# Hybrid attention and S5 block on eight cores: tokens transposed by products with a diagonal, squares on two engines, x in 4 KB rows from two queues, parameters later

## The chip, the cores and the metric

The kernel runs on the 8 NeuronCores of one Trainium2 chip. Each core computes 64 of the 512 output rows, without exchange between the cores. The metric is the device time in microseconds of the slowest core. Time before: 277.11 us, the median of three runs (276.1 to 301.12 us).

## The reference

One decoder block on x (1, 512, 1024), float32: two parallel branches, gated together, then an MLP and a last norm.

```python
h = rmsnorm(x, g_mix)                      # x / sqrt(mean(x^2) + eps) * g
q, k, v, u, gate_a, gate_s = split(h @ w_in)
attn = diff_attention(q, k, v, rel_bias, lam, subln_g, lam_init)   # 8 heads, two softmax maps each
y = s5_ssm(u, a_re, a_im, log_dt, b_re, b_im, c_re, c_im, d)       # 32 groups, 64 complex states
z_val, z_gate = split(gelu(y) @ w_glu)
mixed = sigmoid(gate_a) * attn + sigmoid(gate_s) * z_val * sigmoid(z_gate)
x = x + mixed @ w_out
x = x + square(relu(rmsnorm(x, g_mlp) @ w1)) @ w2
return rmsnorm(x, g_final)
```

## The kernel before

**Tiling.** A core gets x shifted so that its own 64 rows are the last of 512, and the tokens before them are filled with zeros and masked. x lies in SBUF as four tiles of 128 tokens (`xh`, tile t holds tokens 128t to 128t+127). All weights come as units of 512 KB (128 partitions x 1024 floats); there are 124 of them and they are used in a fixed order. Units 0 to 35 go through a ring of eight places (`raw`); unit u may be issued when unit u-8 is used (`unit_used`). Later units go to places that become free on the way (`late`), up to eight in flight.

**SyncE's queue** is written out by hand: four tiles of x (L332), `cols` (L333), units 0 and 1 (L348), the eight parameter transfers of `load_params` (L341: relative bias, one-hot table, x_own twice, b, c, gsub, mask), and then the units, with a late unit (L379) behind each of units 8 to 16. Behind unit 14 it waits until `frow` has been written to memory and loads the first bias. `gsub` and `mask` are one row of memory each, read once for each of the 128 partitions. ScalarE's queue issues the SSM rates and the lambdas (L476), and later the write of `frow` (640 KB), behind unit 5's evacuation.

**The front.** GpSimd builds the identity; TensorE keeps itself busy with 40 transposes of it. For each tile of x ScalarE squares and sums (L482) and takes the root (L486), VectorE takes the reciprocal (L763) and scales the tile (L765), TensorE transposes it in eight pieces (L1173). When the last tile is turned, ScalarE and VectorE copy the eight banks to `hT`, scaled by g_mix (L505, L769), and TensorE starts the units: u units (L1188, L1191: units 0, 3, 6, 9) and query units (L1213).

**Heads.** For each of eight heads h: keys (L1244, eight products of 128x512), a key and two gate units, scores (L1257), and the turn of the weights with `combine` (L1269). SSM work is put between them. In head 0 stands `turn_lam(0)` (L1294, sixteen transposes of the table lam_t), which waits for `lam_built`. After the heads come the products z (L1157 to L1159), the values, the output projection and the MLP. SyncE may load places of `xh` only when z is half or wholly done (L374, L376).

**VectorE's order.** Its instructions run in the order of the code: arguments of the SSM (L731 to L758), the scaling of x, the copies to hT, coefficients, frow, b and c (L821 to L839), the scaling of gsub (L843, which waits for gsub_in), the tables in seven doublings (`grow_tables`, L889 to L907), lam_built, the window powers (L874 to L937), then `pre(0)` (L852) and `post(0)`, which makes `combine` for L1269. The lines around L843:

```python
        dve.wait_ge(gsub_in, 16)
        TS(gsub[:, :], gsub[:, :], (1.0 - LAM_INIT) * 0.5, None, ALU.mult).then_inc(gsub_ready, 1)
```

## Time and profile before

| | us |
|---|---|
| median of three runs | 277.11 |
| the profiled execution | 276.51 |
| its span, first to last instruction on the slowest core | 274.6 |
| span of the eight cores | 268.1 to 274.6 |
| TensorE busy | 258.5 (94%) |
| VectorE busy | 122.0 (44%) |
| ScalarE busy | 64.9 (24%) |
| GpSimd busy | 28.2 (10%) |

The kernel reads 70.83 MB from memory, 261 GB/s over the span. The profile counts f32 products as two instructions. A busy TensorE is one with instructions in flight, not one at its peak; the granted clock (1.00 is 2.4 GHz, 0.50 is 1.2 GHz) stands beside it. The shares are means over stages with different limits, so the rows further down go by stretch.

### The profile page before, as it was taken

How to read it: one execution, taken by the hardware profiler on the slowest of the kernel's cores; microseconds unless marked ns; L12 is line 12 of the kernel's file. 1: busy time of each engine (PE TensorE's matmuls, PEld its weight loads, DVE VectorE, ACT ScalarE, POOL GpSimd, SP SyncE). 2: the span in 40 equal slices, each digit the busy share in tenths (PEclk: the TensorE clock that was granted, in tenths of full speed). 3: DMA queues.
4: the chain of work that ended last, by engine and by line, in shares of the span. 5: the costliest groups of instructions: out<-in, count | busy, mean ns of one | idle time of the engine just before them, and what ended most of it. 6: DMA issues, size and time to landing. Idle time of an engine off the chain costs nothing.

```text
span 274.6 us, 4146 instructions; the slowest of 8 cores (268.1 to 274.6 us)
## 1 busy us (share of the span) xinstructions
PE 258.5 (94%) x1610; PEld 144.4 (53%) x1610; DVE 122.0 (44%) x306; ACT 64.9 (24%) x133; POOL 28.2 (10%) x35
## 2 busy tenths in 40 slices
PE   7687899999999999999999999999899999999972
PEld 7542244445668465455464568789456565433210
DVE  0667999980200898898946531111212122200001
ACT  4872000142721112342064331121221110000002
POOL 7000000001001101034607000000000000000000
PEclk9999599999999999999999999999999999999999
DMA  5998999859996347685779999924999999999991
GB/s 117 345 166 181 339 336 338 281 142 300 295 318 242 115 155 202 178 295 195 239 207 326 314 335 329 355 88 128 288 323 330 323 356 347 340 302 328 325 323 44
DMA packets 22347, 72.02 MB, mean 262 GB/s; under 512 B 3096, under 2 KB 3352, under 8 KB 22328
## 3 DMA queue, kind: packets, MB, share of 16 engines
q1 hardware_dynamic: 21696, 70.82, 80.9%
q10 hardware_dynamic: 632, 0.94, 1.5%
q8 instruction: 13, 0.21, 0.3%
q14 instruction: 6, 0.05, 0.1%
HBM read 70.83 MB, written 0.92 MB: 261 GB/s over the span
## 4 chain that ended last, share of the span: by engine, by line
PE 57%; DMA 34%; SPq 6%; issue 1%; ACT 1%; DVE 0%
PE ps L1244 20%; PE ps L1213 10%; DMA raw<-units 7%; PE ps L1188 6%; DMA late_bbd<-units 5%; DMA late_whi<-units 5%; DMA late_zt<-units 5%; DMA late_pk<-units 5%; DMA late_free<-units 5%; DMA late_lam<-units 4%; PE ps L1257 3%; PE ps L1157 3%; PE ps L1159 3%; PE ps L1158 3%; PE ps L1191 3%; PE ps L1269 3%
## 5 line engine op out<-in xcount | busy, mean ns | idle before, releaser
L1244 PE MATMUL ps<-hT,raw 128*128 128x512 f32 x128 | 56.3, 593 | 0.0
L1244 PEld LDWEIGHTS ps<-hT,raw 128*128 128x128 f32 x128 | 24.2, 190 | 30.5 <-issue 30.5
L1213 PE MATMUL ps<-raw,hT 128*64 128x256 f32 x192 | 24.7, 397 | 2.6 <-DMA raw<-units 2.6
L449 POOL TENSOR_TENSOR bias<-bias,mask 128x512 f32<-128x512 f32 x8 | 11.8, 1476 | 122.7 <-DMA bias<-frow_dram 122.7
L1188 PE MATMUL ps<-raw,hT 128*128 128x512 f32 x48 | 21.7, 601 | 0.0
L1213 PEld LDWEIGHTS ps<-raw,hT 128*64 128x64 f32 x192 | 12.8, 140 | 11.6 <-issue 3.2
L852 DVE CUSTOM_DVE_ANT_0 Pm<-ps,bias 128x512 f32<-128x512 f32 x8 | 5.5, 685 | 27.3 <-PE ps L1257 27.3
L511 ACT ACTIVATE tmp<-ps 128x256 f32<-128x256 f32 x12 | 4.5, 386 | 49.4 <-PE ps L1213 45.4
L1188 PEld LDWEIGHTS ps<-raw,hT 128*128 128x128 f32 x48 | 8.8, 190 | 13.6 <-issue 12.8
L1134 DVE SCALAR_TENSOR_TENSOR fr<-ps,x_rs 128x256 f32<-128x256 f32 x8 | 3.4, 425 | 23.8 <-PE ps L1222 23.8
L1145 DVE TENSOR_TENSOR result<-ps,gfin 128x512 f32<-128x512 f32 x1 | 0.7, 692 | 29.8 <-ACT x_sq L702 29.8
L540 ACT ACTIVATE kT<-ps 128x512 f32<-128x512 f32 x8 | 4.8, 598 | 36.5 <-PE ps L1244 36.5
L1157 PE MATMUL ps<-wT_hi,xh_hi 128*128 128x512 f32 x32 | 13.0, 406 | 0.0
L1159 PE MATMUL ps<-wT_hi,xh_lo 128*128 128x512 f32 x32 | 12.5, 390 | 0.0
L1158 PE MATMUL ps<-wT_lo,xh_hi 128*128 128x512 f32 x32 | 12.5, 389 | 0.0
L1097 DVE TENSOR_SCALAR ZT<-ps,cols 128x512 f32<-128x512 f32 x4 | 3.0, 750 | 20.2 <-PE ps L1159 20.2
L544 ACT ACTIVATE Pm<-Pm,mx 128x512 f32<-128x512 f32 x8 | 5.8, 720 | 25.4 <-DVE mx L856 25.4
L461 POOL TENSOR_TENSOR xh_lo<-xh,xh_hi 128x1024 fp32r<-128x1024 f32 x4 | 11.3, 2834 | 0.0
L1164 PE MATMUL ps<-ident 128*128 128x128 f32 x56 | 9.2, 337 | 1.8 <-POOL ident L436 1.8
L1269 PEld LDWEIGHTS ps<-combine,Pm 128*128 128x128 f32 x64 | 8.3, 191 | 3.7 <-issue 3.1
L1164 PEld LDWEIGHTS ps<-ident 128*128 128x128 f32 x56 | 8.6, 180 | 2.6 <-POOL ident L436 1.8
L1191 PE MATMUL ps<-raw,hT 128*64 128x512 f32 x32 | 9.4, 715 | 0.4 <-DMA raw<-units 0.3
(301 smaller groups left out, 405.6 us busy)
## 6 DMA issues: line engine op xcount, KB each, us to landing
raw<-units SPq DMA_DIRECT2D x36, 512.0 KB, 10.2
late_free<-units SPq DMA_DIRECT2D x26, 512.0 KB, 12.5
late_raw<-units SPq DMA_DIRECT2D x16, 512.0 KB, 11.5
late_lam<-units SPq DMA_DIRECT2D x8, 512.0 KB, 10.3
late_xh<-units SPq DMA_DIRECT2D x8, 512.0 KB, 9.5
xh<-x SPq DMA_DIRECT2D x4, 512.0 KB, 8.3
bias<-frow_dram SPq DMA_DIRECT2D x32, 64.0 KB, 3.1
late_e<-units SPq DMA_DIRECT2D x4, 512.0 KB, 9.3
```

The source lines that it names most:

```text
L449: nc.gpsimd.tensor_tensor(bias[:, h % 2, :], bias[:, h % 2, :], mask[:, :], ALU.add).then_inc(bias_masked, 1)
L461: TT(xh_lo[:, :, t, :], xh[:, :, t, :], xh_hi[:, t, :].bitcast(F32).rearrange("p (h c) -> p h c", h=2), ALU.subtract).then_inc(xh_lo_done, 1)
L1157: MM(dst, a_hi, b_hi, start=start, stop=False)
L1158: MM(dst, a_hi, b_lo, start=False, stop=False)
L1159: return MM(dst, a_lo, b_hi, start=False, stop=stop)
L1164: nc.tensor.transpose(ps[:, 1, 0:P], ident[:, :], ident[:, :])
L1188: mm = MM(ps[:, B_SSM + t, :], hT[:, k, WIN * t - OWN:WIN * t + OWN], w_in, start=(k == 0), stop=(k == KT - 1))
L1191: MM(ps[OWN * e:OWN * e + OWN, B_SSM, :], hT[:, k, first:first + OWN], w_in, start=(k == 0), stop=(k == KT - 1), tile_position=(0, OWN * e))
L1213: mm = MM(ps[OWN * e:OWN * e + OWN, group_bank(g), 0:256].rearrange("p (n v) -> p n v", v=P), rows[:, k, :], columns[:, :, e, :], start=(i ...
L1244: mm = MM(ps[:, B_K, :], raw_of(u)[:, c], hT[:, k, :], start=(k == 0), stop=(k == KT - 1))
L1257: MM(ps[:, B_ATT, :], q_diag[:, h, :], kT[:, :], start=True, stop=True).then_inc(score_ready, 1)
L1269: mm = MM(turned_w(h)[:, t, :], Pm[:, P * t:P * t + P], combine[:, :], start=True, stop=True)
```

## The change

x is laid out with whole rows of 4 KB and comes from two queues: tiles 0 and 2 from SyncE's, tiles 1 and 3 from ScalarE's, where rates, cols and lambdas are put between and behind them. ScalarE squares tiles 0 and 2, VectorE tiles 1 and 3 (a multiply with a sum, behind its SSM arguments). VectorE no longer scales x ahead of the transposes: it multiplies the identity by the reciprocal roots into `diag`, and TensorE makes a product of the x tile with diag in place of each transpose. x itself is scaled later, in place, between the window powers and pre(0), and ScalarE's split of x waits for that. The products of the lambdas move behind the diagonals. The parameters are spread: relative bias and one-hot behind unit 1, b and c behind unit 3, mask and gsub behind unit 11, x_own behind unit 22.

The rest of the diff, left out here, turns every place of a unit into two halves of 512 columns (the four late places in `xh` are now strided: two halves in neighbouring token rows), with the same indices changed in the products. VectorE's wait before `grow_tables` now counts both squares' semaphores.

```diff
@@ -151,7 +151,7 @@
     mask = sb("mask", [P, SEQ])
 
     hT = sb("hT", [P, KT, SEQ])
-    xh = sb("xh", [P, 2, TOK, D_MODEL // 2])
+    xh = sb("xh", [P, TOK, D_MODEL])
     bias = sb("bias", [P, 2, SEQ])
     Pm = sb("Pm", [P, SEQ])
     kT = sb("kT", [P, SEQ])
...
@@ -200,6 +201,8 @@
     b_nat = sb("b_nat", [P, 2, PAIRS, SSM_GROUP], offset=at["u_sb"] + 2048)
     bt = sb("bt", [P, 4, PAIRS, SSM_GROUP], offset=at["u_sb"] + 4096)
     c_nat = sb("c_nat", [P, 2, PAIRS, SSM_GROUP], offset=at["u_own"])
+    junk2 = sb("junk2", [P, 1024], offset=at["wT"] + 4096)
+    diag = sb("diag", [P, TOK, P], offset=at["kT"])
     em = sb("em", [P, 2, 1024], offset=at["lam_T"] + 8192)
     em2 = sb("em2", [P, 2, 1024], offset=at["wT"])
     lamv = sb("lamv", [P, 2, 2, HEAD_DIM], offset=at["lam_T"])
...
@@ -328,17 +331,24 @@
 
     @block.sync
     def _(sp):
-        for t in range(TOK):
-            sp.dma_start(xh[:, :, t, :], x[P * t:P * t + P, :].rearrange("p (h c) -> p h c", h=2)).then_inc(x_in[t], 16)
-        sp.dma_start(cols[:, :], cols_of).then_inc(cols_in, 16)
-
-        def load_params():
-            for src, dst, done in ((rel_bias, rb[:, :], rel_in), (onehot, oneh[:, :], rel_in),
-                                   (x[SEQ - OWN:, 0:512], x_own[0:OWN, :], x_own_in), (x[SEQ - OWN:, 512:], x_own[OWN:P, :], x_own_in),
-                                   (ssm_bc[:, 0:2], b_nat[:, :, :, :], bc_in), (ssm_bc[:, 2:4], c_nat[:, :, :, :], bc_in),
-                                   (bass.AP(sub_gain.tensor, 0, [[0, P], [1, V_DIM]]), gsub[:, :], gsub_in),
-                                   (bass.AP(key_mask.tensor, 0, [[0, P], [1, SEQ]]), mask[:, :], mask_in)):
-                sp.dma_start(dst, src).then_inc(done, 16)
+        for t in (0, 2):
+            sp.dma_start(xh[:, t, :], x[P * t:P * t + P, :]).then_inc(x_in[t], 16)
+
+        def load_rows():
+            for src, dst in ((rel_bias, rb[:, :]), (onehot, oneh[:, :])):
+                sp.dma_start(dst, src).then_inc(rel_in, 16)
+
+        def load_bc():
+            sp.dma_start(b_nat[:, :, :, :], ssm_bc[:, 0:2]).then_inc(bc_in, 16)
+            sp.dma_start(c_nat[:, :, :, :], ssm_bc[:, 2:4]).then_inc(bc_in, 16)
+
+        def load_masks():
+            sp.dma_start(mask[:, :], bass.AP(key_mask.tensor, 0, [[0, P], [1, SEQ]])).then_inc(mask_in, 16)
+            sp.dma_start(gsub[:, :], bass.AP(sub_gain.tensor, 0, [[0, P], [1, V_DIM]])).then_inc(gsub_in, 16)
+
+        def load_x_own():
+            for e in range(2):
+                sp.dma_start(x_own[OWN * e:OWN * e + OWN, :], x[SEQ - OWN:, 512 * e:512 * e + 512]).then_inc(x_own_in, 16)
 
         def load_unit(u):
             n = u - U_LATE
...
@@ -391,7 +406,13 @@
         for u in range(U_LATE):
             load_unit(u)
             if u == 1:
-                load_params()
+                load_rows()
+            if u == 3:
+                load_bc()
+            if u == 11:
+                load_masks()
+            if u == K_UNIT[3] + 1:
+                load_x_own()
             if u == K_UNIT[0] + 2:
                 load_bias(0)
             if u == K_UNIT[1] + 2:
...
@@ -470,7 +491,10 @@
     def _(act):
         COPY = ACT.Identity
 
-        for src, dst, done in ((ssm_rates, prm[:, 0:3, :], rates_in),
+        for src, dst, done in ((x[P:2 * P, :], xh[:, 1, :], x_in[1]),
+                               (ssm_rates, prm[:, 0:3, :], rates_in),
+                               (x[3 * P:4 * P, :], xh[:, 3, :], x_in[3]),
+                               (cols_of, cols[:, :], cols_in),
                                (bass.AP(lambdas.tensor, 0, [[0, P], [1, 4 * HEAD_DIM]]),
                                 lamv[:, :, :, :].rearrange("p a b d -> p (a b d)"), lam_in)):
             act.dma_start(dst, src).then_inc(done, 16)
...
@@ -478,11 +502,14 @@
         def square_x(t):
             act.wait_ge(x_in[t], 16)
             if t:
-                act.wait_ge(x_squared, t)
-            nc.scalar.activation(junk[:, :].rearrange("p (h c) -> p h c", h=2), xh[:, :, t, :], ACT.Square, accum_out=ms[:, 0, t:t + 1]).then_inc(x_squared, 1)
+                act.wait_ge(x_squared, 1)
+            nc.scalar.activation(junk[:, :], xh[:, t, :], ACT.Square, accum_out=ms[:, 0, t:t + 1]).then_inc(x_squared, 1)
 
         def root_x(t):
-            act.wait_ge(x_squared, t + 1)
+            if t % 2:
+                act.wait_ge(x_squared_dve, t // 2 + 1)
+            else:
+                act.wait_ge(x_squared, t // 2 + 1)
             nc.scalar.activation(ms[:, 1, t:t + 1], ms[:, 0, t:t + 1], ACT.Sqrt, bias=eps_t[:, :],
                                  scale=1.0 / D_MODEL).then_inc(x_rt, 1)
 
...
@@ -495,9 +522,10 @@
         nc.scalar.activation(prm[:, 4, :], prm[:, 3, :], ACT.Exp).then_inc(prep_act, 1)
 
         nc.scalar.activation(own_ms[:, 3:4], eps_t[:, :], ACT.Sqrt).then_inc(table_loaded, 1)
-        for t in range(TOK):
+        for t in (0, 2):
             square_x(t)
             root_x(t)
+            root_x(t + 1)
 
         act.wait_ge(cols_in, 16)
         for k in range(0, KT, 2):
...
@@ -560,7 +588,8 @@
 
         def split_xh(t):
             act.wait_ge(drive_mm, 2)
-            nc.scalar.activation(xh_hi[:, t, :].rearrange("p (h c) -> p h c", h=2), xh[:, :, t, :], COPY).then_inc(xh_hi_done, 1)
+            act.wait_ge(x_scaled, t + 1)
+            nc.scalar.activation(xh_hi[:, t, :], xh[:, t, :], COPY).then_inc(xh_hi_done, 1)
 
         def set_decay():
 
...
@@ -731,13 +760,7 @@
         TT(row(A_DT), row(A_RE), row(DT), ALU.mult).then_inc(args_ready, 1)
         TH = LOG_DT
         link(TT(row(TH), row(A_IM), row(DT), ALU.mult))
-        dve.wait_ge(lam_in, 16)
-        for j in range(2):
-            link(TT(lamv[:, j, 0, :], lamv[:, j, 0, :], lamv[:, j, 1, :], ALU.mult))
-        settle()
-        for j in range(2):
-            nc.vector.tensor_reduce(nlam[:, j:j + 1], lamv[:, j, 0, :], mybir.AxisListType.X, ALU.add).then_inc(lam_dots, 1)
-
+        settle()
 
         BIG = 1.5 * 2.0 ** 23
         C1 = 6.28125
...
@@ -758,11 +781,33 @@
         STT(out=row(ABS), in0=row(RED), scalar=-1.0, in1=row(RED), op0=ALU.mult, op1=ALU.max).then_inc(args_ready, 1)
 
 
-        for t in range(TOK):
+        def square_x(t):
+            dve.wait_ge(x_in[t], 16)
+            if t > 1:
+                dve.wait_ge(x_squared_dve, 1)
+            nc.vector.tensor_tensor_reduce(out=junk2[:, :], in0=xh[:, t, :], in1=xh[:, t, :], scale=1.0, scalar=0.0,
+                                           op0=ALU.mult, op1=ALU.add, accum_out=ms[:, 0, t:t + 1]).then_inc(x_squared_dve, 1)
+
+        def diag_rstd(t):
             dve.wait_ge(x_rt, t + 1)
             nc.vector.reciprocal(rstd[:, t:t + 1], ms[:, 1, t:t + 1]).then_inc(x_rstd, 1)
             dve.wait_ge(x_rstd, t + 1)
-            TS(xh[:, :, t, :], xh[:, :, t, :], rstd[:, t:t + 1], None, ALU.mult).then_inc(x_scaled, 1)
+            if t == 0:
+                dve.wait_ge(ident_set, 2)
+            TS(diag[:, t, :], ident[:, :], rstd[:, t:t + 1], None, ALU.mult).then_inc(x_diag, 1)
+
+        square_x(1)
+        diag_rstd(0)
+        diag_rstd(1)
+        square_x(3)
+        diag_rstd(2)
+        diag_rstd(3)
+        dve.wait_ge(lam_in, 16)
+        for j in range(2):
+            link(TT(lamv[:, j, 0, :], lamv[:, j, 0, :], lamv[:, j, 1, :], ALU.mult))
+        settle()
+        for j in range(2):
+            nc.vector.tensor_reduce(nlam[:, j:j + 1], lamv[:, j, 0, :], mybir.AxisListType.X, ALU.add).then_inc(lam_dots, 1)
         dve.wait_ge(cols_in, 16)
         for k in range(1, KT, 2):
             dve.wait_ge(turned, k + 1)
...
@@ -938,6 +984,9 @@
             settle()
 
         weigh_windows()
+        dve.wait_ge(turned, KT)
+        for t in range(TOK):
+            TS(xh[:, t, :], xh[:, t, :], rstd[:, t:t + 1], None, ALU.mult).then_inc(x_scaled, 1)
         pre(0)
         post(0)
 
...
@@ -1168,9 +1217,9 @@
 
 
         for t in range(TOK):
-            pe.wait_ge(x_scaled, t + 1)
+            pe.wait_ge(x_diag, t + 1)
             for k in range(KT):
-                mm = nc.tensor.transpose(ps[:, turn_bank(k), P * t:P * t + P], xh[:, k // 4, t, P * (k % 4):P * (k % 4) + P], ident[:, :])
+                mm = MM(ps[:, turn_bank(k), P * t:P * t + P], xh[:, t, P * k:P * k + P], diag[:, t, :], start=True, stop=True)
                 if t == TOK - 1:
                     mm.then_inc(turned, 1)
 
```

## Rows read from the trace of the kernel before

**Rows 1.** Table of cores: span, mean granted clock; then one die's median.
```profile
core 1: 268.1 us, clock 0.997
...
core 7: 274.6 us, clock 0.985
...
die 1 (median of its cores): 270.7 us, clock 0.987
```

**Rows 2.** Chain of waits of core 7: start us, duration us, what.
```profile
30.60 3.68 PE ps L1191 x8
...
41.52 1.72 PE ps L1191 x8
...
70.05 1.90 PE ps L1294 x16
71.94 0.86 PE ps L1257 x2
72.80 6.87 PE ps L1244 x16
79.67 0.84 PE ps L1269 x8
...
191.44 13.74 DMA late_bbd<-units
```

**Rows 3.** Waits of SyncE's queue, core 7: total us, times, longest us.
```profile
SPq L376 <- PE ps L1159: 10.0, 1, 10.0
```

**Rows 4.** Windows of core 7: busy us of each engine, granted clock, DMA, GB/s.
```profile
26.00:28.00 2.00, 0.00 (x0) 0.00 (x0) 1.97 (x7) 0.00 (x0) 0.00 (x0) 0.86 0.92 310
28.00:30.00 2.00, 1.64 (x8) 0.76 (x8) 1.81 (x7) 0.00 (x0) 0.00 (x0) 0.50 0.99 301
...
34.00:36.00 2.00, 2.00 (x6) 0.88 (x5) 1.93 (x16) 0.00 (x0) 0.00 (x0) 0.93 0.97 354
```

**Rows 5.** Timeline of core 7: start us, us, engine, line, operation, idle before.
```profile
9.89 0.75 DVE L765 TENSOR_SCALAR xh<-xh,rstd 128x1024 f32<-128x1024 f32 x1
...
10.69 1.09 PE L1173 MATMUL ps<-ident,xh 128*128 128x128 f32 x8 [1.79 <-DVE xh L765]
...
15.44 2.42 ACT L505 ACTIVATE hT<-ps,cols 128x512 f32<-128x512 f32 x4 [1.47 <-PE ps L1173]
...
28.36 1.97 PE L1213 MATMUL ps<-raw,hT 128*64 128x256 f32 x8 [2.62 <-DMA raw<-units]
...
57.80 1.22 DVE L904 TENSOR_TENSOR lam_t<-em 128x1024 f32<-128x1024 f32 x1
```

**Rows 6.** Timeline of core 1, VectorE and TensorE.
```profile
30.82 0.23 DVE L843 TENSOR_SCALAR gsub<-gsub 128x128 f32<-128x128 f32 x1
...
58.28 1.22 DVE L904 TENSOR_TENSOR lam_t<-em 128x1024 f32<-128x1024 f32 x1
...
64.45 1.97 PE L1294 MATMUL ps<-ident,lam_t 128*128 128x128 f32 x16
```

**Rows 7.** Timelines of VectorE: first core 4, then core 0.
```profile
58.21 2.29 DVE L904 TENSOR_TENSOR lam_t<-em 128x1024 f32<-128x1024 f32 x1
...
32.13 0.23 DVE L843 TENSOR_SCALAR gsub<-gsub 128x128 f32<-128x128 f32 x1
```

**Rows 8.** Timelines of SyncE's queue: first row core 7, the others core 1.
```profile
11.41 0.67 SPq L341 DMA_DIRECT2D mask<-key_mask  x1
...
11.63 0.66 SPq L341 DMA_DIRECT2D mask<-key_mask  x1
...
34.15 0.33 SPq L348 DMA_DIRECT2D raw<-units  x1
```

**Rows 9.** Issue to landing, us last: mask core 7; mask, unit 11 of core 1.
```profile
mask<-key_mask SPq DMA_DIRECT2D x1, 256.0 KB, 15.3
...
mask<-key_mask SPq DMA_DIRECT2D x1, 256.0 KB, 9.6
...
raw<-units SPq DMA_DIRECT2D x1, 512.0 KB, 9.6
```

More of the change, by code:

```diff
@@ L178, in late_places @@
         t = sb(f"late_{name}", [P, places, 1024], offset=offset)
-        return [t[:, i, :] for i in range(places)]
-    free_p, bbd_p, bbT_p, bb_p, decay_p, e1_p, lam_p, cbd_p, raw_p, qd_p, pk_p, xh_p, xhi_p, whi_p, zt_p = (
+        return [t[:, i, :].rearrange("p (h c) -> p h c", h=2) for i in range(places)]
+    free_p, bbd_p, bbT_p, bb_p, decay_p, e1_p, lam_p, cbd_p, raw_p, qd_p, pk_p, xhi_p, whi_p, zt_p = (
         late_places(name, places, at[first] + skip) for name, first, skip, places in
@@ L184, in build @@
          ("e1", "E1", 0, 2), ("lam", "lam_t", 0, 4), ("cbd", "cbd", 0, 1), ("raw", "raw", 0, RING), ("qd", "q_diag", 0, 1),
-         ("pk", "Pm", 0, 1), ("xh", "xh", 0, 4), ("xhi", "lam_T", 8192, 2), ("whi", "u_sb", 0, 2), ("zt", "hT", 0, 4)))
+         ("pk", "Pm", 0, 1), ("xhi", "lam_T", 8192, 2), ("whi", "u_sb", 0, 2), ("zt", "hT", 0, 4)))
     raw_p = raw_p[U_LATE % RING:] + raw_p[:U_LATE % RING]
+    xh_p = [xh[:, 2 * (j % 2):2 * (j % 2) + 2, 512 * (j // 2):512 * (j // 2) + 512] for j in range(4)]
     late = (free_p + bbd_p + bbT_p + bb_p + decay_p + raw_p[0:2] + e1_p + raw_p[2:3] + lam_p + cbd_p + raw_p[3:]
@@ L378, in load_unit @@
                 sp.wait_ge(unit_used, U_OUT)
-            sp.dma_start(late[place], units[u]).then_inc(late_in[n % LATE_FLIGHTS], 16)
+            dst, src = late[place], units[u]
+            if place in range(L_XH, L_XHI):
+                src = src.rearrange("p (h c) -> p h c", h=2)
+            else:
+                dst = dst.rearrange("p h c -> p (h c)")
+            sp.dma_start(dst, src).then_inc(late_in[n % LATE_FLIGHTS], 16)
         def load_bias(h):
@@ L908, in grow_tables @@
             settle()
-        dve.wait_ge(x_squared, TOK)
+        dve.wait_ge(x_squared, TOK // 2)
+        dve.wait_ge(x_squared_dve, TOK // 2)
         dve.wait_ge(tables_seeded, 6)
@@ L1208, in own_unit @@
                 k = 2 * i + k2
-                columns = raw_of(u)[:, 512 * k2:512 * k2 + 512].rearrange("p (n e v) -> p n e v", e=2, v=P)
+                columns = raw_of(u)[:, k2, :].rearrange("p (n e v) -> p n e v", e=2, v=P)
                 if ready is not None:
@@ L1242, in keys @@
             for k in range(KT):
-                c = slice(P * k, P * k + P)
-                mm = MM(ps[:, B_K, :], raw_of(u)[:, c], hT[:, k, :], start=(k == 0), stop=(k == KT - 1))
+                c = slice(P * (k % 4), P * (k % 4) + P)
+                mm = MM(ps[:, B_K, :], raw_of(u)[:, k // 4, c], hT[:, k, :], start=(k == 0), stop=(k == KT - 1))
             mm.then_inc(unit_used, 1)
@@ L1367, in values @@
                     mm = MM(o_part(n)[OWN * e:OWN * e + OWN, :], ZT[:, k, OWN * h:OWN * h + OWN],
-                            raw_of(U_WV + h)[:, P * k:P * k + P], start=(k == 0), stop=(k == KT - 1),
+                            raw_of(U_WV + h)[:, k // 4, P * (k % 4):P * (k % 4) + P], start=(k == 0), stop=(k == KT - 1),
                             tile_position=(0, OWN * e))
@@ L1383, in row_unit @@
             for e in range(2):
-                mm = MM(ps[OWN * e:OWN * e + OWN, B_MLP, :], rows[:, k, :], raw_of(u)[:, 512 * e:512 * e + 512],
+                mm = MM(ps[OWN * e:OWN * e + OWN, B_MLP, :], rows[:, k, :], raw_of(u)[:, e, :],
                         start=False, stop=stop, tile_position=(0, OWN * e), skip_group_check=True)
```

13 lines of the change are left out of this document (7 added, 6 removed).

## The prediction

> **What bounds the kernel now.** I read the table of cores first. The time is that of the slowest core, core 7 with 274.6 us, and it stands alone: core 1 has 268.1 us, the median of its own die is 270.7 us [rows 1]. Then the chain of waits of core 7, in order of time [rows 2]. Of its 228 pieces I show seven. Up to 30.6 us it follows transfers; from there to about 187 us it is TensorE without a gap; from 191 us it is one stream of weight units to the end, started when the products at L1159 set free their places, for which SyncE had waited 10.0 us [rows 2, 3]. So the last stretch begins when TensorE is done, and whatever delays TensorE before it delays the end by as much. From the start of the first table transposes (L1294, 70.05 us) to the end core 7 needs 204.5 us; core 1 needs 268.1 - 64.5 = 203.6 us [rows 1, 2, 6]. I therefore forecast one moment, the start of L1294, and add 204.5 us.
>
> What sets core 7 apart lies ahead of that moment. Its windows show the granted clock at 0.50 (1.2 GHz) from 28 to 34 us, after TensorE had stood idle for 2.62 us, until 28.36 us, waiting for a weight unit [rows 4, 5]. At the low clock eight products of L1191 take 3.68 us; the next time they take 1.72 us [rows 2]. Core 1 has no such stall and reaches L1294 5.6 us sooner. The cause stands in the landings: the key mask, issued at 11.4 us with the units behind it in the same queue, was 15.3 us on its way on core 7 and 9.6 us on core 1 [rows 8, 9]. That is the part the change could win: 5.6 us on core 7, and never more than 274.6 - 270.7 = 3.9 us of the time before another core is the slowest.
>
> VectorE is the second chain. It starts the tables (L889) right behind `TS(gsub...)` at L843, which waits for gsub_in, and ends them with L904 at 57.80 + 1.22 = 59.02 us; TensorE asks for lam_built at 70.05 us [rows 2, 5]. Cover on core 7: 11.0 us. On core 1 the tables end at 58.28 + 1.22 = 59.50 us for a TensorE that comes at 64.45 us: 5.0 us [rows 6].
>
> **The change, part by part.**
>
> *Parameters later.* gsub is now issued behind unit 11, which waits until unit 3 is used. On core 1 unit 11 is issued at 34.15 us; the mask follows, 0.66 us of issue, and then gsub, at about 35.2 us [rows 8]. But L843 did not move: VectorE comes to it at 30.8 us [rows 6], waits there, and behind it stand all tables, the window powers, the new scaling of x and pre(0). This wait did not exist.
> When does gsub land? SyncE's queue is worked off in order. Unit 11 lands on core 1 at 34.15 + 9.6 = 43.75 us [rows 8, 9], far behind its issue, since the stream is behind. In the last stretch, with eight units in flight, a unit takes 13.74 us, so 1.7 us per 512 KB [rows 2]. Out of the stream ahead of unit 11 go the mask (256 KB), gsub (64 KB) and x_own (2 x 128 KB), 576 KB, so 1.9 us. The start of the stream (below) gives 0 to 3 us, I take 1.4. Unit 11 lands at 40.5 us. Mask and gsub behind it are 320 KB: 1.1 us at the stream's rate, and up to 5.5 us more if they go as on core 7, where the mask landed at 11.41 + 15.3 = 26.7 us and on core 1 at 11.63 + 9.6 = 21.2 us [rows 8, 9]. The write of frow, which ScalarE issues soon after unit 5, shares the engines with them. I take 2.0 us, near the low end because core 7 is the one that stands alone, and keep 1.1 and 6.6. gsub lands at 42.5 us.
> From L843 to the end of L904 VectorE needs 59.50 - 30.82 = 28.7 us [rows 6]: 71.2 us. GpSimd's bias sums now fall inside the tables; on core 4 such a meeting made L904 2.29 instead of 1.22 us [rows 6, 7], so 1.1 us for one (0 and 2.1 are the bounds): 72.3 us on core 1. Core 0 reaches L843 at 32.13 us instead of 30.82 [rows 6, 7], 1.3 us later, and I give the slowest core the same: 73.6 us.
>
> *Stall removed at the front.* With mask, gsub and x_own out of the way units 2 and 3 land before they are needed, and core 7 would come to L1294 at 64.5 us like core 1. It would wait there for lam_built another 9 us. The gain is swallowed whole, and on all eight cores, since each has only about 5 us of cover.
>
> *The clock.* TensorE is idle some 7 to 9 us ahead of L1294. After 2.6 us of idle the clock fell to 0.50 and it was back for nearly all of 34 to 36 us, 5.9 us after work had come back [rows 4, 5]; half of that is lost: 3.0 us. I take 3.0 again (bounds 1.5 and 5).
> The Trainium skill ("TensorE: Matmul & The Clock Gate", Part 4) says that PE-mode transposes do not count as busy for the clock. The first work after the stall is sixteen transposes, 1.90 us at full clock; by that rule the clock would rise that much later and the time would be about 2 us longer than the sum says. No row here shows a recovery on transposes.
>
> *Transposes become products with a diagonal.* L1173 takes 1.09 us for eight [rows 5]. An f32 product is two instructions: four of 64 columns take 0.84 us (L1269), eight of 512 columns 6.87 us (L1244) [rows 2]. One of 128 columns lies between 0.21 and 0.86 us; weights plus a quarter of 0.86 speak for 0.21, so 32 cost 6.9 us instead of 4.4. *x arrives in 4 KB rows from two queues; ScalarE and VectorE share the squares; no scaling ahead of the transposes.* Before, L1173 starts at 10.69 us, held up tile by tile by the arrival of x [rows 5]. The second queue brings tiles earlier, but the rates now stand behind 512 KB in ScalarE's queue, and two Exp, VectorE's argument steps and the Sqrt table stand behind the rates. I put the first diagonal at about 10 us, so the products end at about 17 us; the last tile's first one is done at 15.5 us, where the copies to hT began before (15.44) [rows 5]. I cost this at nothing; the queue hides it, because unit 11 is held up by the stream and not by unit 3: it would land at 40.5 us also if unit 3 were used 3 us later. At 0.43 us per product the front would end 7 us later and that cover would be gone: unit 11 issued at 41, landed at 44 us, plus 3.5 us for the time.
> The Trainium skill ("DMA: Bandwidth & Descriptors", Rules for kernel authors) says that spreading DMAs over several issuing queues adds no bandwidth, as all use the same engines. By it the allowance of 1.4 us for the start would be nothing and the time 1.4 us longer.
>
> *Scaling of x moved.* Four of 0.75 us (L765) [rows 5] now stand between the window powers and pre(0): 3.0 us. With L904 ended at 73.6, the powers at about 76 and the scaling at 79, pre(0) and the exponentials give `combine` at about 82.5; TensorE wants it (L1269) after L1294, L1257 and L1244, at 73.6 + 1.9 + 0.9 + 6.9 + 3.0 = 86.3 us [rows 2]. Hidden by 4 us; without that cover it would cost up to 3. b and c get two units more ahead of them and lose x_own: they land before 21.2 + 3.4 - 0.9 = 23.7 us, ahead of the work in front of L843. x_own is asked for only among the products at L1157, the mask with the first bias row.
>
> **Sum.** L1294 starts at 73.6 instead of 70.05 us: +3.6. Clock: +3.0. Span 274.6 + 6.6 = 281.2 us. The profiled execution took 276.5 us, 1.9 more than its span of 274.6, and the median of the runs is 277.1: 283.1 to 283.7 us. I say 283.5 us.
>
> **Rivals.**
> *Even.* gsub lands at 38 to 39.5 us, because the stream has less ahead than I think. Then the tables end at about 68.5 us, TensorE idles 4 us, the clock still falls: 276.5 - 1.5 + 3.0 = 278 us. It decides if gsub lands before about 39 us. For it: how fast x comes in its new form no row shows, and 0 to 3 us hang on it. Against: even the full 3 us and the 1.9 us leave unit 11 at 38.9 us and gsub behind it. Chance 0.22.
> *Faster.* The tables never bind and core 7's stall is simply gone: 276.5 - 3.9 = 272.6 us, or down to 271. For it: the stall is real, and its cause is moved. It needs lam_built by 65 us, so gsub by 36, one microsecond after its issue and ahead of the unit that stands before it in the queue. Chance 0.05.
> *Slow broadcast.* The mask behaves as on core 7 on some core, or the products cost double: 4 us more, 287 to 288 us. For it: core 7's row; the slowest core counts. Chance 0.15.
> My forecast has 0.58, its own range is 279.5 to 287.
>
> **How the numbers follow.** 278 to 288 us leaves out the faster case and the tails. The limit of 2%, about what can be told from no change, lies at 282.7 us. Of my forecast's chance 0.42 lie above it, 0.16 below. Slower: 0.42 + 0.14 = 0.56; faster: 0.05; within 2%: 0.39.
>
> **What would show it.** In the profile after: VectorE idle ahead of L843 for 9 to 13 us with DMA gsub as releaser; no idle time of TensorE ahead of units 2 and 3 on any core; idle time of 5 to 9 us ahead of L1294, released by VectorE, on all eight cores, with a clock of 0.5 behind it. Spans of the cores would lie within 3 us of each other, near 280. I am wrong if VectorE's wait is under 7 us, or if the products of the front take over 10 us.

## The result, and the profile after

The kernel after takes 293.35 us, the median of four runs (290.95 to 293.73), against 276.61 us for the kernel before on the same chip: ratio 1.060, 95% interval 1.052 to 1.0675. The range had ended at 288. The profiled execution took 293.73 us with a span of 291.9 us on core 6. In this text core 6 stands for the kernel after, as core 7 did for the kernel before.

The table of cores after: all eight have become slow, where before one stood alone [rows 1].

```profile
core 3: 290.7 us, clock 0.952
core 4: 284.0 us, clock 0.976
...
core 6: 291.9 us, clock 0.954
...
die 0 (median of its cores): 286.4 us, clock 0.961
die 1 (median of its cores): 288.7 us, clock 0.962
```

The list of waits of core 6 (total us, times, longest us) holds four that the kernel before did not have in this size:

```profile
DVE gsub L888 <- DMA gsub<-sub_gain: 12.3, 1, 12.3
...
DVE prm L760 <- ACT prm L520: 10.7, 1, 10.7
...
PE ps L1343 <- DVEq L960: 9.4, 1, 9.4
...
PE ps L1222 <- DVE diag L797: 6.8, 1, 6.8
```

L888 is the old L843, L1343 the old L1294, L1222 the old L1173. The first and third are the forecast wait on gsub and what follows from it. The second and fourth are a late front. The chain of waits of core 6 (start us, duration us, what) ties them into one line:

```profile
1.20 9.27 DMA prm<-ssm_rates
10.50 0.22 ACT prm L520
...
11.19 1.28 ACT L524
...
14.28 0.30 DVE diag L797
14.62 9.23 PE ps L1222 x64
...
35.83 5.36 PE ps L1237 x12
41.20 0.33 SPq L358
...
42.05 8.03 DMA gsub<-sub_gain
...
78.70 2.21 DVE lam_t L949
81.01 3.67 PE ps L1343 x16
84.69 1.71 PE ps L1306 x2
86.39 7.09 PE ps L1293 x16
```

Read it from the top. The rates, 24 KB, land 9.3 us after their issue; the exponentials and the table of the square root (1.28 us) follow, so the first diagonal is made at 14.3 us. The 32 products take 9.2 us. Unit 3's products end at 41.2 us, and only then SyncE may issue unit 11, the mask and gsub. gsub lands at 50.1 us, the tables end at 80.9, and TensorE starts L1343 at 81.0 us, where the kernel before was at 70.05 us [rows 2]. Over the eight cores L1343 starts at 77.9 to 83.4 us after 6.9 to 10.7 us of idle time, and VectorE waits 10.8 to 14.6 us for gsub. On each of them the products with the diagonals start 4.1 to 4.2 us after the rates have landed (at 9.1 to 10.7 us), so the rates set the start of the front everywhere.

Windows of core 6 (the columns are those of [rows 4]) give the clock and the stream:

```profile
10.00:12.00 2.00, 0.00 (x0) 0.00 (x0) 1.08 (x7) 1.24 (x3) 0.00 (x0) 0.91 0.99 349
12.00:18.00 6.00, 3.38 (x16) 3.38 (x17) 4.27 (x15) 3.82 (x10) 0.00 (x0) 0.50 1.01 177
...
28.00:30.00 2.00, 2.00 (x6) 0.85 (x5) 1.72 (x15) 0.98 (x2) 0.00 (x0) 1.00 0.06 23
30.00:32.00 2.00, 2.00 (x7) 0.45 (x5) 1.07 (x7) 0.00 (x0) 0.00 (x0) 1.00 0.00 0
...
80.00:82.00 2.00, 0.99 (x5) 0.99 (x6) 1.75 (x7) 0.00 (x0) 0.00 (x0) 0.50 1.00 408
...
84.00:86.00 2.00, 2.00 (x6) 1.15 (x5) 1.87 (x3) 1.73 (x3) 0.00 (x0) 0.50 0.04 8
86.00:88.00 2.00, 2.00 (x5) 0.91 (x4) 0.85 (x3) 1.27 (x3) 0.00 (x0) 0.82 0.00 0
160.00:170.00 10.00, 10.00 (x34) 4.74 (x34) 4.46 (x5) 1.97 (x5) 3.29 (x2) 0.87 0.98 336
170.00:180.00 10.00, 10.00 (x78) 6.52 (x78) 3.22 (x10) 2.95 (x7) 0.00 (x0) 0.84 0.74 264
```

From 28 to 32 us the DMA engines do almost nothing: the eight places of the ring hold units that TensorE is not done with, and unit 8 is issued at 31.1 us. Some microseconds ahead of unit 11 the stream is not behind, it is stopped. From 12 to 18 us the clock is at 0.50 (1.2 GHz), behind the 6.8 us that TensorE waited for the first diagonal; it is at 0.50 again from 80 to 86 us. Between 160 and 180 us core 6 gets 0.84 to 0.87; core 7 gets 0.88 and 0.84 there, and the other six cores 1.00. The landings on core 6 (issue to landing, us last), for unit 11, the mask and gsub:

```profile
raw<-units SPq DMA_DIRECT2D x1, 512.0 KB, 4.5
...
mask<-key_mask SPq DMA_DIRECT2D x1, 256.0 KB, 6.7
...
gsub<-sub_gain SPq DMA_DIRECT2D x1, 64.0 KB, 8.0
```

The first four experiments ran on one chip whose cores 4 to 7 had a lower granted clock in nearly all executions of every kernel, so of those only cores 0 to 3 are read.

### The profile page after: what moved, and what is told of

Read it like the earlier page. It is cut to its first block, busy times and chain, and to the rows that moved or that the text cites. A ratio compares the mean times of both kernels' runs of the same rounds, so it can differ in the third digit from the quotient of the medians.

```text
span 291.9 us, 4219 instructions; the slowest of 8 cores (284.0 to 291.9 us)
## 1 busy us (share of the span) xinstructions
PE 264.8 (91%) x1642; PEld 151.6 (52%) x1642; DVE 122.4 (42%) x314; ACT 62.7 (21%) x129; POOL 27.6 (9%) x35
## 4 chain that ended last, share of the span: by engine, by line
PE 52%; DMA 32%; DVE 11%; SPq 2%; ACT 2%; issue 1%; ACTq 0%; DVEq 0%
PE ps L1293 17%; PE ps L1262 8%; DMA late_bbd<-units 5%; DMA late_zt<-units 5%; DMA late_free<-units 5%; DMA late_whi<-units 4%; DMA late_pk<-units 4%; DMA late_lam<-units 4%; PE ps L1237 4%; PE ps L1306 3%; DMA prm<-ssm_rates 3%; PE ps L1222 3%; DMA gsub<-sub_gain 3%; PE ps L1206 3%; PE ps L1208 2%; PE ps L1207 2%
## 5 line engine op out<-in xcount | busy, mean ns | idle before, releaser
L1293 PE MATMUL ps<-hT,raw 128*128 128x512 f32 x128 | 57.2, 600 | 0.0
L1293 PEld LDWEIGHTS ps<-hT,raw 128*128 128x128 f32 x128 | 24.7, 193 | 31.5 <-issue 31.5
L1262 PE MATMUL ps<-raw,hT 128*64 128x256 f32 x192 | 24.0, 391 | 0.0
L470 POOL TENSOR_TENSOR bias<-bias,mask 128x512 f32<-128x512 f32 x8 | 11.2, 1397 | 135.0 <-DMA bias<-frow_dram 135.0
L1237 PEld LDWEIGHTS ps<-raw,hT 128*128 128x128 f32 x48 | 8.8, 190 | 12.8 <-issue 12.0
L1222 PE MATMUL ps<-diag,xh 128*128 128x128 f32 x64 | 9.2, 316 | 6.8 <-DVE diag L797 6.8
L1343 PE MATMUL ps<-ident,lam_t 128*128 128x128 f32 x32 | 5.6, 349 | 9.4 <-DVEq L960 9.4
L1194 DVE TENSOR_TENSOR result<-ps,gfin 128x512 f32<-128x512 f32 x1 | 0.7, 690 | 30.8 <-ACT x_sq L731 30.8
L1183 DVE SCALAR_TENSOR_TENSOR fr<-ps,x_rs 128x256 f32<-128x256 f32 x8 | 3.4, 424 | 23.8 <-PE ps L1271 23.8
L1222 PEld LDWEIGHTS ps<-diag,xh 128*128 128x128 f32 x64 | 9.0, 231 | 7.0 <-DVE diag L797 7.0
L1207 PE MATMUL ps<-wT_lo,xh_hi 128*128 128x512 f32 x32 | 12.4, 389 | 0.0
## 6 DMA issues: line engine op xcount, KB each, us to landing
xh<-units SPq DMA_DIRECT2D x8, 512.0 KB, 10.5
late_xhi<-units SPq DMA_DIRECT2D x4, 512.0 KB, 11.1
```

The costliest lines, as they stand in the source:

```text
L470: nc.gpsimd.tensor_tensor(bias[:, h % 2, :], bias[:, h % 2, :], mask[:, :], ALU.add).then_inc(bias_masked, 1)
L1207: MM(dst, a_hi, b_lo, start=False, stop=False)
L1222: mm = MM(ps[:, turn_bank(k), P * t:P * t + P], xh[:, t, P * k:P * k + P], diag[:, t, :], start=True, stop=True)
L1237: mm = MM(ps[:, B_SSM + t, :], hT[:, k, WIN * t - OWN:WIN * t + OWN], w_in, start=(k == 0), stop=(k == KT - 1))
L1262: mm = MM(ps[OWN * e:OWN * e + OWN, group_bank(g), 0:256].rearrange("p (n v) -> p n v", v=P), rows[:, k, :], columns[:, :, e, :], start=(i ...
L1293: mm = MM(ps[:, B_K, :], raw_of(u)[:, k // 4, c], hT[:, k, :], start=(k == 0), stop=(k == KT - 1))
```

## The experiments

e1 to e4 are compared by the mean span of cores 0 to 3 over all executions. The kernel before has 270.0 us there (270.1 and 270.2 us on the chips of e5 to e12), and the kernel after 287.2 us on the chip of the result. Their times, set by cores 6 and 7, are 289.54 us for the kernel before, 296.24 (e1), 295.98 (e2), 291.92 (e3) and 296.21 (e4); what was expected of e1 to e4 is held against moments and spans instead. e5 to e12 are compared by the ratio of their time to that of the kernel before on the same chip, with its 95% interval.

**e1, gsub early.** The kernel after with one line moved:

```diff
         def load_bc():
             sp.dma_start(b_nat[:, :, :, :], ssm_bc[:, 0:2]).then_inc(bc_in, 16)
             sp.dma_start(c_nat[:, :, :, :], ssm_bc[:, 2:4]).then_inc(bc_in, 16)
+            sp.dma_start(gsub[:, :], bass.AP(sub_gain.tensor, 0, [[0, P], [1, V_DIM]])).then_inc(gsub_in, 16)
         def load_masks():
-            sp.dma_start(gsub[:, :], ...).then_inc(gsub_in, 16)
```

> The changed kernel with one transfer put back: gsub is loaded right behind b and c (behind unit 3) instead of behind the mask at unit 11; mask and x_own stay late. Theory (the wait for gsub holds the tables, and the tables hold TensorE): VectorE's wait ahead of the gsub line goes from 12.3 us to nothing, the tables end near 67 us, TensorE comes to the first table transposes at 71 to 72 us and finds them ready, the clock does not fall there; that takes 9.4 us of idle and 2.9 us of low clock off: 279 to 282 us, what is left over the kernel before being the late front. Rival (the loss lies in the front and the rest of the change, and the wait merely fills time that would be lost anyway): above 288 us.

Cores 0 to 3: 276.4 us. VectorE no longer waits at L888 (37.3 to 38.4 us), and L1343 starts at 71.0 to 72.0 us without idle time, as expected. So moving 64 KB back takes 10.8 of 17.2 us away, and 6.4 us stay.

**e2, rates first.** ScalarE issues ssm_rates ahead of x1:

```diff
-        for src, dst, done in ((x[P:2 * P, :], xh[:, 1, :], x_in[1]),
-                               (ssm_rates, prm[:, 0:3, :], rates_in),
+        for src, dst, done in ((ssm_rates, prm[:, 0:3, :], rates_in),
+                               (x[P:2 * P, :], xh[:, 1, :], x_in[1]),
```

> The changed kernel with the SSM rates issued ahead of x tile 1 on ScalarE's queue, nothing else. Theory (the rates land at 10.5 us behind 512 KB, and Exp, the arguments and the Sqrt table wait for them): the rates land at about 2.5 us, the first diagonal comes at 11 us instead of 14.3, units start 3 to 4 us earlier, so gsub is issued 3 to 4 us earlier, and as the stream is ahead of its units, lands that much earlier too: 289 to 290 us. Rival (the stream sets when gsub lands, as the prediction had it): gsub lands where it did, within 1 us, and the time is 293.

Cores 0 to 3: 282.4 us. The products start at 11.0 to 12.2 us instead of 13.3 to 14.9, the first unit's at 19.1 to 20.2 instead of 23.2 to 25.0, and L1343 at 73.8 to 77.7 us, still after 6.5 to 10.1 us of idle time. VectorE has gsub at 44.0 to 47.9 us, before at 48.1 to 53.6, so the rival, that the stream sets its landing, falls. The late rates account for 4.8 us even while the wait on gsub stands: the ring of eight couples the two. The rates did not land at 2.5 us as expected, but at 4.4 to 7.0 us. They come 0.2 us behind SyncE's first tile of x on each of the eight cores, as in e3 and in all later kernels that load whole tiles with the rates first (one core of e9 has 0.7 us, one of e10 0.3). In the kernel after, where the rates are second in their queue, they land 0.2 to 0.3 us behind SyncE's second tile on seven cores and 0.9 us on one. In the kernel before they land 4.8 to 6.1 us ahead of the first tile.

**e3, both edits.**

> Both: gsub behind b and c, rates first. Theory: no wait at the tables, front 3 to 4 us earlier than in the changed kernel but still some 4 us later than in the kernel before, since 32 products replace 32 transposes; TensorE is at the table transposes at 67 to 68 us on all cores, against 64.5 on seven cores and 70 on one before: 274 to 277 us, even with the kernel before or a little under it. Rival (the moved scaling of x or the squares on VectorE cost something later): over 280.

Cores 0 to 3: 272.7 us, so 14.5 of the 17.2 us are gone; e1's 10.8 and e2's 4.8 nearly add up. L1343 starts at 66.8 to 68.6 us, as expected. The products now start 1.7 us after tile 1 has landed (at 9.0 to 10.8 us), on all eight cores: in VectorE's order `square_x(1)` stands ahead of the first diagonal, and tile 1 is second in ScalarE's queue. The rates are no longer what the front waits for.

**e4, the kernel before with gsub late.** All else as before; gsub alone is issued behind unit 11.

```diff
-        (bass.AP(sub_gain.tensor, 0, [[0, P], [1, V_DIM]]), gsub[:, :], gsub_in),
...
+            if u == 11:
+                sp.dma_start(gsub[:, :], bass.AP(sub_gain.tensor, 0, [[0, P], [1, V_DIM]])).then_inc(gsub_in, 16)
```

> The kernel before with one transfer moved: gsub alone is loaded behind unit 11, all else as it was. Theory: here the front is early and the stream late, so the landing is set by the stream: unit 11 landed at 42 to 45 us and gsub comes just behind it, VectorE waits 12 to 15 us, the tables end at 73 to 75 us, TensorE idles some 9 us and the clock falls: 281 to 285 us, which is what the prediction gave the whole change. Rival (a small transfer overtakes the units, or VectorE has slack enough): 277 us.

Cores 0 to 3: 284.1 us, 14.1 more than before. Here the front is on time (first unit's products at 16.6 to 18.7 us), and still gsub lands late. The timelines of core 1, VectorE, then TensorE:

```profile
44.99 0.23 DVE L844 TENSOR_SCALAR gsub<-gsub 128x128 f32<-128x128 f32 x1 [13.90 <-DMA gsub<-sub_gain]
...
75.90 3.67 PE L1295 MATMUL ps<-ident,lam_t 128*128 128x128 f32 x16 [11.08 <-DVEq L915]
```

Unit 11, issued at 34.45 us, landed 8.7 us later, at 43.15 us; gsub landed 1.8 us behind it. On cores 0, 2 and 3 it came at 47.3 to 49.6 us. VectorE waits 13.9 to 18.9 us on the four cores, more than the 12 to 15 expected. The place of one 64 KB transfer costs 14.1 us in the kernel before, where the whole change costs 17.2 us; in the changed kernel (e1) it is 10.8 us, so the two losses overlap.

**e5, the kernel before with the change's order of parameters, gsub kept early** (b, c and gsub behind unit 3, the mask behind unit 11, x_own behind unit 22).

> The kernel before with the parameters spread as in the change, but gsub kept ahead of VectorE's need: b, c and gsub behind unit 3, mask behind unit 11, x_own behind unit 22; front, transposes and the single queue for x as before. Theory (the stall of core 7 ahead of units 2 and 3 came from mask and x_own in front of them, and it is the only thing in the front that the change could win): no core waits for units 2 or 3, all reach the table transposes at 64 to 66 us, spans 268 to 271 us, up to 4 us under the kernel before where one of its cores has the stall. Rival (the mask's slow landing at its new place hurts as much, or the stall has another cause): no difference.

276.26 us, ratio 0.999 (0.996 to 1.0015). No core of the profiled execution waits for units 2 or 3, yet the time is the same. The kernel before has no profile on this chip, so how often the stall stood there is not known; over the executions that the ratio uses its cores have a mean span of 270.7 us, those of e5 270.6 us. On that chip cores 6 and 7 were the slowest in nearly all runs, of this kernel (means 273.4 and 272.6 us against 268.1 to 271.2 for the others) and of the one before (272.1 and 273.2 against 269.2 to 271.2), and windows of e5 show why. Core 6, then core 1, same stretch:

```profile
135.00:155.00 20.00, 20.00 (x139) 10.69 (x139) 9.00 (x16) 7.50 (x12) 6.13 (x4) 0.89 0.93 290
```
```profile
135.00:155.00 20.00, 20.00 (x171) 11.72 (x171) 10.91 (x20) 9.24 (x17) 5.88 (x3) 1.00 1.01 314
```

TensorE is busy all the time on both; core 6 gets 0.89 of the clock, core 1 all of it. (The counts, 139 and 171, differ by more than the clock, as core 6 is some microseconds behind and in another mix of work.) Core 7 gets 0.89 too, and both got 0.92 to 0.94 from 20 to 67 us. A stall that only some cores have is worth nothing while another core is slow for another reason.

**e6, e3 with x scaled ahead and transposed against the identity again.**

```diff
-            TS(diag[:, t, :], ident[:, :], rstd[:, t:t + 1], None, ALU.mult).then_inc(x_diag, 1)
+            TS(xh[:, t, :], xh[:, t, :], rstd[:, t:t + 1], None, ALU.mult).then_inc(x_scaled, 1)
...
-                mm = MM(ps[:, turn_bank(k), P * t:P * t + P], xh[:, t, P * k:P * k + P], diag[:, t, :], start=True, stop=True)
+                mm = nc.tensor.transpose(ps[:, turn_bank(k), P * t:P * t + P], xh[:, t, P * k:P * k + P], ident[:, :])
```

> The changed kernel with gsub early and the rates first (the third run), and in addition the products with the diagonal undone: VectorE scales each tile of x ahead of the transposes, no scaling later. Squares on two engines and 4 KB rows from two queues stay. Theory (the 64 instructions of the products take 7.4 us at the high clock and 9 us when it has fallen, against 4.4 us for the transposes): the front's end, the first product of unit 0, moves from 18.3 to 21.2 us in the third run to 15.5 to 17.5 us, and the spans go down by 2.5 to 4 us, to about 269 us on an undisturbed die. Rival (the front is bound by the arrival of x and the roots, not by the products): within 1 us of the third run.

277.98 us, ratio 1.003 (0.9994 to 1.007). The front starts at 11.0 to 13.7 us and the first unit's products at 17.3 to 20.3 us, before 16.3 to 18.05. The expected 15.5 to 17.5 us and 269 us are missed: the mean span of a core is 273.0 us, and e7, with the products, has the same. So with two queues for x, undoing the products wins nothing. The transposes start 2.2 us after tile 1 has landed (8.8 to 11.6 us), and the last tile lands at 12.3 to 14.5 us. Whether it is the second queue that makes the tiles late, e10 tests.

**e7, e3 with 64 instead of 40 warm-up transposes of the identity.**

```diff
-    WARM_START, WARM_OUT, WARM_H2 = 40, 6, 10
+    WARM_START, WARM_OUT, WARM_H2 = 64, 6, 10
```

> The third run (gsub early, rates first) with 64 instead of 40 transposes of the identity at the start, so that TensorE is busy until about 10 us and the clock does not fall ahead of the products. Theory: the products take 7.4 us on all cores instead of 7.4 to 9.0, spans down by 0 to 1.6 us depending on the core. Rival (the clock does not depend on those transposes, or they delay the products): no gain, or 1 us slower.

278.18 us, ratio 1.0055 (1.003 to 1.008). With at most 1.8 us of idle time ahead of the diagonals the 32 products take 7.3 to 7.4 us on the seven cores where they follow without a gap; on cores 0 to 3 of e3 they took 7.41 or 9.04. That is their price at full clock: 0.23 us each. The clock explains up to 9.04 - 7.41 = 1.6 us of the front on the cores where it falls. The mean span of a core is 273.1 us, as in e9, the same kernel with 40 transposes on another chip, so no gain is seen: the products start at 10.9 to 12.8 us and the first unit's at 18.2 to 20.3 us.

**e8, the kernel after with gsub used late.** No transfer is moved. VectorE's wait and scaling are put behind the tables and the window powers:

```diff
-        dve.wait_ge(gsub_in, 16)
-        TS(gsub[:, :], gsub[:, :], (1.0 - LAM_INIT) * 0.5, None, ALU.mult).then_inc(gsub_ready, 1)
...
         weigh_windows()
+        dve.wait_ge(gsub_in, 16)
+        TS(gsub[:, :], gsub[:, :], (1.0 - LAM_INIT) * 0.5, None, ALU.mult).then_inc(gsub_ready, 1)
```

> The changed kernel with no transfer moved at all, but VectorE's wait for gsub and its scaling put behind the tables and window powers. Theory (the place of the wait in VectorE's order is what costs, not the late load): same as the first run with gsub loaded early, TensorE at the table transposes at 71 to 72 us without idle time, 276 to 277 us on an undisturbed die. Rival (what costs is the traffic of the late mask and gsub in the stream): spans stay above 283 us.

281.90 us, ratio 1.019 (1.013 to 1.025). The timelines of core 1, VectorE, then TensorE:

```profile
69.62 0.23 DVE L986 TENSOR_SCALAR gsub<-gsub 128x128 f32<-128x128 f32 x1
...
69.50 1.95 PE L1262 MATMUL ps<-raw,hT 128*64 128x256 f32 x16
71.38 1.97 PE L1343 MATMUL ps<-ident,lam_t 128*128 128x128 f32 x16
```

No wait at gsub, no idle time ahead of L1343 on any core (it starts at 70.2 to 72.4 us), and its sixteen transposes take 1.97 us, at full clock. The mean span of cores 0 to 3 is 276.3 us, within the expected 276 to 277 and the same as the 276.4 of e1, where gsub came early. This is the cleanest proof that the wait, not the traffic of the late gsub, is the cost; that the late mask costs nothing, e5 shows. What stays, 1.9%, comes with the front: the first unit's products start at 22.5 to 24.7 us.

**e9 to e11, from the change back to one queue.** e9 is e3 on another chip. e10 issues all of x and cols from SyncE's queue, still in rows of 4 KB, and leaves ScalarE's queue the rates and lambdas:

```diff
-        for t in (0, 2):
+        for t in range(TOK):
             sp.dma_start(xh[:, t, :], x[P * t:P * t + P, :]).then_inc(x_in[t], 16)
+        sp.dma_start(cols[:, :], cols_of).then_inc(cols_in, 16)
```

e11 is e10 with e6's edit.

> The same edit as e3 (the scaling row of sub_gain behind c_nat, ssm_rates ahead of x1 on ScalarE's queue), to have it beside the two kernels that follow. If the place of the two transfers is all that the change costs, 275 to 277 us, the time of the kernel before. If the front costs 1 to 2 us even with the rates first, 277 to 280 us, as in e6 and e7.

> e9 with all four tiles of x and cols issued from SyncE's queue ahead of the first unit, still in rows of 4 KB; ScalarE's queue issues only ssm_rates and lambdas. Theory: the tiles on ScalarE's queue land late since SyncE's queue goes on to the units meanwhile. Then the rates land at 2 to 4 us, x3 by 11 us, the products start at about 10 us, the first unit's products at 16.5 to 18 us as before the change, the table transposes at 64 to 66 us, and the time is 274 to 276.5 us. Rival: 2 MB of x take as long to land on one queue as on two, and what holds the front is the length of the products and copies; then the first unit's products start at 18 to 20 us as in e7 and the time is 277 to 279 us.

> e10 with x scaled ahead and transposed against the identity, as before the change; of the change the rows of 4 KB, the shared squares and the later parameters are left. Theory (the two queues delay the front): the first unit's products at 16 to 17.5 us and 273 to 276 us. Rival (the products with the diagonals save the scaling on the path): 1 to 2 us slower than e10. Other rival (nothing of the change is worth anything by itself): 276.3 us, as e5.

| | us | ratio, 95% | first unit's products, us | mean span of a core, us |
|---|---|---|---|---|
| before, this chip | 276.19 | | | 270.1 |
| e9 | 277.53 | 1.0056 (1.001 to 1.010) | 19.5 to 21.6 | 273.1 |
| e10 | 275.62 | 1.0001 (0.996 to 1.004) | 17.0 to 21.1 | 271.6 |
| e11 | 274.57 | 0.993 (0.990 to 0.996) | 15.3 to 19.0 | 270.7 |

The times lie in the ranges expected (277 to 280, 274 to 276.5 and 273 to 276 us), while the first unit's products start later than expected on some cores. The second queue costs about 1.5 us of a core's span, the products another 0.9 us. The landings of x show the first. With two queues (e9) tile 1 lands at 9.4 to 10.9 us and the last tile at 13.6 us on the mean of the cores; with one (e10) tile 1 lands at 7.6 to 10.2 us and the last at 12.4 us. In e9 the products start 1.7 us after tile 1 on all eight cores, as VectorE's timeline of core 0 shows:

```profile
9.62 1.23 DVE L788 CUSTOM_DVE_ANT_0 junk<-xh 128x1024 f32<-128x1024 f32 x1 [2.46 <-DMA xh<-x]
...
10.96 0.29 DVE L797 TENSOR_SCALAR diag<-ident,rstd 128x128 f32<-128x128 f32 x1
```

In e10 that holds for six cores (1.7 to 1.8 us), and on cores 1 and 2 the rates set the start. The longer wait also costs clock: in e9 the products take 9.04 us on seven of eight cores and 7.47 on core 1; in e10 they take 7.4 to 7.8 us on six cores, 9.04 on core 2 and 9.4, with a gap, on core 5. Core 1's timelines of TensorE, for e9, e10, e11 in turn, show the steps without that loss of clock:

```profile
12.13 7.47 PE L1222 MATMUL ps<-diag,xh 128*128 128x128 f32 x64 [3.20 <-DVE diag L797]
19.53 1.94 PE L1240 MATMUL ps<-raw,hT 128*64 128x512 f32 x8
```
```profile
11.39 7.41 PE L1220 MATMUL ps<-diag,xh 128*128 128x128 f32 x64 [2.27 <-DVE diag L795]
18.73 1.94 PE L1238 MATMUL ps<-raw,hT 128*64 128x512 f32 x8
```
```profile
10.57 1.97 PE L1215 MATMUL ps<-ident,xh 128*128 128x128 f32 x16 [2.48 <-DVE xh L793]
13.59 1.97 PE L1215 MATMUL ps<-ident,xh 128*128 128x128 f32 x16 [1.05 <-DVE xh L793]
15.72 1.94 PE L1233 MATMUL ps<-raw,hT 128*64 128x512 f32 x8 [0.16 <-ACT hT L531]
```

In e11 the transposes are short enough to follow the tiles as they come; in e9 and e10 the products, once started, run longer than the tiles need to arrive. e11 is the fastest version, but its cores are on the mean no faster than before (270.7 against 270.1 us): its slowest core lies 2.1 us above the mean of the eight, before 3.7 us. That fits the stall of the odd core being gone, as [rows 2, 4, 5] suggested, and stays within the 3.9 us that the prediction set as the most; it is not shown, since the kernel before has no profile on this chip. I would not lean on 0.7%: the median of the kernel before itself was 275.4 to 277.1 us in the runs beside e5 to e12.

**e12, e11 with each tile in two transfers with rows of 2 KB.** In e9 to e11 the rates landed after 3.5 to 7.2 us, issued at the same 0.76 us as in the kernel before, where it was 1.6 to 2.1 us. Was it the size of the pieces of x?

> e11 with each tile of x issued as two transfers of 128 rows of 2 KB instead of one of 128 rows of 4 KB; everything else as e11. Theory: the small ssm_rates transfer, issued at 0.76 us in each of them, lands after 1.6 to 2.3 us where x travels in pieces of 2 KB (before, e5) and after 3.6 to 7.2 us where it travels in pieces of 4 KB (e9, e10, e11), so it will land within 2.5 us on all eight cores here. Then ScalarE's exponentials no longer wait for it, and what starts the front is the arrival of x: the first transposes at 9.5 to 11 us, and the time is 273.5 to 275 us, within 0.5% of e11. Rival: it is the order or the squares, not the size of the pieces, that holds the rates; they land after 3.6 to 7.2 us as in e11, and eight issues instead of four on SyncE's queue make the units later: 275 to 277 us.

275.56 us, ratio 1.006 (1.001 to 1.010). The rates landed after 3.0 to 5.7 us: less than in e11, but far from the 2.5 us that the theory wanted, and the first transposes start at 10.9 to 12.9 us, not at 9.5 to 11. The size of the pieces is not the reason. The rates land 0.2 to 1.0 us behind SyncE's first transfer, which is now half a tile, as they landed 0.2 us behind the whole tile in e11 (one timeline per core, all eight). So what they go with is the first transfer of the other queue; why they ran ahead of it in the kernel before, no run separates.

## Why the prediction was off

**Right: the mechanism and the sign.** VectorE's wait (9 to 13 us forecast, 10.8 to 14.6 measured), its releaser, no stall ahead of units 2 and 3, TensorE's idle time ahead of L1343 on all cores (5 to 9 us forecast, 6.9 to 10.7 measured) with the clock at 0.50 behind it, and the gain of the mask swallowed. e1, e4 and e8 show the cause from three sides. The spans were to lie within 3 us of each other, near 280; they lie at 284.0 to 291.9 us, since gsub lands at 48.0 to 53.6 us, core by core.

**Wrong: the step that cost the front at nothing.** "I put the first diagonal at about 10 us, so the products end at about 17 us." The price of the products was nearly right (0.23 for 0.21 us). The sentence before it names what was missed, that "the rates now stand behind 512 KB in ScalarE's queue", and put no number on it. They landed at 10.5 us instead of 2.5. The first diagonal came at 14.3 us, the clock fell while TensorE waited, and the products took 9.2 us. They ended at 23.8 us, 6.8 us later than predicted. I had named 10 us of products as what would refute me; they take 9.0 to 10.2 us, past it on core 3, and the late start did the greater part. "The second queue brings tiles earlier" held for tile 1 (6.4 to 8.6 us, before 9.2 to 11.1) and not for the last tile (13.6 us on the mean of the cores, before 13.1). e1 against e3 gives the price of the rates' place: 276.4 - 272.7 = 3.7 us. e8's 1.9% says that the whole front costs about 5 us of the time with no wait on gsub, and 6.3 us of a core's mean span (277.0 against 270.7).

**Wrong: "the queue hides it, because unit 11 is held up by the stream and not by unit 3".** The reading of [rows 8, 9] was right for the kernel before, and e4 confirms it (issue 34.45, landing 43.15 us). But the same front that I had costed at nothing delays every unit's use. The stream was ahead, as allowed for (unit 7 lands at 28.3 us on core 1, before at 32.2; the allowances were 1.9 and 1.4 us). But then it ran into the full ring and all but stood still from 28 to 32 us; unit 11 was issued at 41.2 us. The fallback in the text ("issued at 41, landed at 44 us, plus 3.5 us for the time") gives 283.5 + 3.5 = 287 us, with the issue right to 0.2 us. It is right on what a front 7 us late does, and the front was 6.8 us late; but it was tied to products of double cost, and late rates were the condition that came.

**Mis-sized: from unit 11 to gsub.** The term was 2.0 us, with 1.1 and 6.6 as bounds. Core 6 shows 50.1 - 45.7 = 4.4 us, the eight cores 2.4 to 6.3 us, e4's core 1 1.8 us. These values are inside the bounds, but the slowest core counts, and the text took the low end "because core 7 is the one that stands alone".

**Small terms.** From L888 to the end of the tables core 6 needs 80.9 - 50.1 = 30.8 us where 28.7 + 1.1 was set: the meeting with GpSimd's sums hit two instructions (L949 took 2.21 us, against 1.22 [rows 6], and L943 1.75 us, against 0.68 for its neighbours), the upper bound of 2.1. The clock term of 3.0 us was right to within 1.5 us: the low clock lasted 2.9 to 5.7 us from the return of work, and half of that, an estimate, is 1.5 to 2.9 us. From L1343 to the end cores 0 to 5 need 205.2 to 207.3 us. Core 6 needs 210.9 us and core 7 208.1 us: both get 0.84 to 0.88 of the clock between 160 and 180 us, which no term held. The scaling of x was hidden, as forecast.

**The sum again.** Forecast for L1343 73.6 us, measured 81.0: unit 11 landed 45.7 for 40.5 (+5.2), gsub behind it +2.4, tables +1.0, less the 1.3 that I had given the slowest core: +7.3 of the 7.4. Behind it 210.9 for 207.5, +3.4 us. The span was 291.9 for 281.2.

**The clock behind L1343, and the two queues.** L1343 gives the recovery on transposes that no row had. On core 6 work came back at 81.0 us and the clock was still 0.50 at 86 and on the mean 0.82 from 86 to 88, so it rose at about 86.7 us, 5.7 us later. Over the eight cores this took 2.9 to 5.7 us, so the 5.9 us of core 7 before [rows 4, 5] was no constant to build on. On cores 1 and 7 the clock rose while L1343 still ran, with nothing but transposes behind the idle time. TensorE's timeline of core 7 (L1306 is the first product), then its windows:

```profile
79.62 3.35 PE L1343 MATMUL ps<-ident,lam_t 128*128 128x128 f32 x16 [9.19 <-DVEq L960]
82.81 1.02 PE L1306 MATMUL ps<-kT,q_diag 128*128 128x512 f32 x2
```
```profile
79.60:82.40 2.80, 2.78 (x13) 2.78 (x14) 2.50 (x14) 1.20 (x2) 0.00 (x0) 0.50 0.06 22
82.40:82.60 0.20, 0.20 (x4) 0.20 (x3) 0.20 (x2) 0.12 (x1) 0.00 (x0) 0.76 0.00 0
82.60:84.00 1.40, 1.40 (x7) 0.78 (x6) 1.40 (x3) 1.38 (x3) 0.00 (x0) 1.00 0.05 12
```

The rule of the Trainium skill ("TensorE: Matmul & The Clock Gate", Part 4), that PE-mode transposes don't count as busy for the clock, would have kept it low until products had run. The measurement decides against it here. With two queues for x, core 1 moved 252 GB/s in the first 20 us (e9), with one 250 GB/s (e10), and two were slower by 1.5 us. The rule of the Trainium skill ("DMA: Bandwidth & Descriptors", Rules for kernel authors), that several queues add no bandwidth, agrees with that.
